# Two token tiles of q/k norms ahead of the S5 matrices, small S5 loads ahead of two weight blocks

## The diff under test

The small S5 loads and the gains q and k are issued before `w_last` and `weights(3)`. On VectorE tiles 0 and 1 of q and k are summed and normed before it reads the turned S5 matrices, tiles 2 and 3 after the S5 taps; the scratch of tiles 0 and 1 (`qn`) moves so that it overlaps nothing in use then. ScalarE's four roots are spread among its copies, and the first gate's copy stands before the last root. The functions `sums_qk`, `turned`, `rope` and `norm_qk` are moved up and otherwise unchanged.

```diff
-        qn = view(100, NT, 512)
+        qn = [view(126 + 2 * t, 512) for t in range(2)] + [view(100 + 2 * t, 512) for t in range(2)]
...
                 wait_reg(sp, pe_left, l + 1)
-                sp.dma_start(w_last, lay("w_in", l)[:, C_KS + CW:C_KS + 2 * CW + 24].rearrange("(k p) n -> p k n", p=P))\
-                  .then_inc(last_in, 16)
-                weights(3)
                 for i, name in enumerate(("s5_a_re", "s5_a_im")):
                     small(s5_in, sa[:, i, :], lay(name, l).rearrange("(t g) n -> (g n) t", g=2))
...
                 small(head_in, k_gain[:, :], lay("k_gain", l).partition_broadcast(P))
+                sp.dma_start(w_last, lay("w_in", l)[:, C_KS + CW:C_KS + 2 * CW + 24].rearrange("(k p) n -> p k n", p=P))\
+                  .then_inc(last_in, 16)
+                weights(3)
                 weights(4)
...
-                for g in TOKS[1]:
+                for g in TOKS[1][:3]:
                     evac(g)
-                for g in [("u", 0), ("u", 1)] + TOKS[2] + [("kc", 0), ("vc", 0)] + TOKS[3]:
+                qk_roots(0)
+                for g in TOKS[1][3:] + [("u", 0)]:
                     evac(g)
-                for t in range(NT - 1):
-                    qk_roots(t)
-                qk_roots(NT - 1)
+                qk_roots(1)
+                for g in [("u", 1)] + TOKS[2] + [("kc", 0), ("vc", 0)] + TOKS[3]:
+                    evac(g)
+                qk_roots(2)
+                evac_fill(0)
+                qk_roots(3)
                 act.wait_ge(ng_copied, NT)
                 act.activation(gsig.rearrange("p t n -> p (t n)"), gsig.rearrange("p t n -> p (t n)"), ACT.Tanh, scale=0.5)\
                    .then_inc(gsig_ready, 1)
-                for i in range(2):
-                    evac_fill(i)
+                evac_fill(1)
...
                 dve.sem_inc(lb_ready, 1)
+                if l == 0:
+                    dve.wait_ge(rope_done, 2)
+                dve.wait_ge(head_in, 32)
+                for t in range(2):
+                    sums_qk(t)
+                    norm_qk(t)
                 dve.wait_ge(s5_tr, 1)
                 dve.tensor_copy(cT[:, 0, :, :].rearrange("p b c -> p (b c)"), bank[:, S5B, 0:2 * P]).then_inc(s5_mat, 1)
...
                         r.then_inc(taps_ready, 1)
+                for t in range(2, NT):
+                    sums_qk(t)
+                    norm_qk(t)
...
-                if l == 0:
-                    dve.wait_ge(rope_done, 2)
-                dve.wait_ge(head_in, 32)
-                for t in range(NT):
-                    sums_qk(t)
-                    norm_qk(t)
                 dve.wait_ge(pj_done, GIDX[("tk", NT - 1)] + 1)
                 chunk_scan()
```

More of the change, by code:

```diff
@@ L789, in group @@
                     for k in range(GRP):
-                        r = pe.transpose(b[:, P * k:P * k + P], qn[:, t, P * k:P * k + P], ident[:, :])
+                        r = pe.transpose(b[:, P * k:P * k + P], qn[t][:, P * k:P * k + P], ident[:, :])
                 elif kind == "tk":
@@ L1509, in _, with sums_qk @@
                 dve.sem_inc(lb_ready, 1)
+                def sums_qk(t):
+                    if t < NT:
+                        rows, cols, width, src = slice(0, P), slice(16 * t, 16 * t + 16), D, raw[:, t, :]
+                        dve.wait_ge(pj_evac, GIDX[("tok", 5, t)] + 1)
+                    else:
+                        rows, cols, width, src = slice(0, NCMP), slice(64, 66), P, kcraw[0:NCMP, :]
+                        dve.wait_ge(pj_evac, GIDX[("cmp", 0)] + 1)
+                    do(TT(sq[rows, 0:width], src, src, ALU.mult))
+                    do(dve.tensor_reduce(qstat[rows, 0, cols], sq[rows, 0:width].rearrange("p (n d) -> p n d", d=DH),
+                                         AX.X, ALU.add))
+                    TS(qstat[:, 1, cols], qstat[:, 0, cols], 1.0 / DH, EPS, ALU.mult, ALU.add).then_inc(qk_mean, 1)
+                    dve.wait_ge(qk_root, t + 1)
+                    do(dve.reciprocal(qstat[:, 0, cols], qstat[:, 2, cols]))
@@ new lines, in turned @@
+                def turned(x, rows, col, slot):
+                    n = int(np.prod(x.shape[1:-1]))
+                    x1, x2 = x[..., 0:HALF], x[..., HALF:2 * HALF]
+                    tab = [y[rows, col, :] for y in (cost, sint)]
+                    for i in range(len(x.shape) - 2):
+                        tab = [y.unsqueeze(1) for y in tab]
+                    c, s = (y.broadcast_to(list(x1.shape)) for y in tab)
+                    tmp = [rtmp[rows, i, slot:slot + n, :] for i in range(4)]
+                    if len(x.shape) == 4:
+                        tmp = [y.rearrange("p (a b) d -> p a b d", a=x.shape[1]) for y in tmp]
+                    return x1, x2, c, s, tmp
@@ new lines, in rope @@
+                def rope(parts, rows, col):
+                    parts = [turned(x, rows, col, slot) for x, slot in parts]
+                    for x1, x2, c, s, tmp in parts:
+                        for i, (u, w) in enumerate(((x1, c), (x2, s), (x2, c), (x1, s))):
+                            link(TT(tmp[i], u, w, ALU.mult))
+                    link.sync()
+                    for x1, x2, c, s, tmp in parts:
+                        link(TT(x1, tmp[0], tmp[1], ALU.subtract))
+                        link(TT(x2, tmp[2], tmp[3], ALU.add))
+                    link.sync()
@@ new lines, in norm_qk @@
+                def norm_qk(t):
+                    r = qstat[:, 0, 16 * t:16 * t + 16]
+                    Q = qn[t].rearrange("p (g d) -> p g d", d=DH)
+                    K = raw[:, t, 512:1024].rearrange("p (b g d) -> p b g d", b=2, d=DH)[:, :, 0:2, :]
+                    rk = r[:, 8:16].rearrange("p (b g) -> p b g", b=2)[:, :, 0:2].unsqueeze(3).broadcast_to([P, 2, 2, DH])
+                    for j in range(KVH):
+                        link(TT(Q.rearrange("p (g j) d -> p g j d", j=KVH)[:, :, j, :],
+                                raw[:, t, 256 * j:256 * j + 256].rearrange("p (g d) -> p g d", d=DH),
+                                bc(r[:, GRP * j:GRP * j + GRP], DH), ALU.mult))
+                    do(TT(K, K, rk, ALU.mult))
+                    link(TT(Q, Q, mid(q_gain[:, :], 8), ALU.mult))
+                    do(TT(K, K, k_gain[:, :].unsqueeze(1).unsqueeze(1).broadcast_to([P, 2, 2, DH]), ALU.mult))
+                    rope([(Q, 0), (K, 8)], slice(0, P), t)
+                    dve.sem_inc(qk_ready, 1)
@@ L1597, in chunk_scan @@
                     TT(s5x[:, 1, :, 1:S5J], s5w[0][:, :, 0:n], s5w[2][:, :, 0:n], ALU.add).then_inc(states_ready, 1)
[L1599 to L1652, removed]
```

## The program it belongs to

```python
h = rmsnorm(x, norm_mix[l])
z = h @ w_in[l]
q, kc, vc, ks, vs, kw, vw, nsa_g, u, g_a, g_s = jnp.split(z, split_at, axis=-1)
o_a = nsa_mixer(q, kc, vc, ks, vs, kw, vw, nsa_g, positions, q_gain[l], k_gain[l], ...)
#   inside: rope_partial(rmsnorm(heads(q, 8), q_gain), pos), the same for ks and kw with k_gain
o_b = s5_mixer(u, s5_a_re[l], s5_a_im[l], s5_log_dt[l], s5_b_re[l], ..., s5_glu[l])
merged = jax.nn.sigmoid(g_a) * (o_a @ proj_nsa[l]) + jax.nn.sigmoid(g_s) * (o_b @ proj_s5[l])
x = x + merged @ w_out[l]
x = x + hier_moe(rmsnorm(x, norm_ffn[l]), ...)      # 32 experts, the longer half of the time
```

## The kernel as it stood

| | before |
|---|---|
| time, median of 3 runs (lowest to highest) | 2008.51 us (2006.98 to 2011.86) |
| profiled execution: time | 2007.55 us |
| its span | 2005.8 us |
| TensorE matmuls busy | 1712.3 us, 85% |
| VectorE busy | 567.3 us, 28% |
| ScalarE busy | 401.9 us, 20% |
| mean DMA rate | 247 GB/s |

### Profiler output for the unedited kernel

One profiled execution on the slowest core, in us unless ns is written; L12 is line 12 of the kernel. 1 busy time (PEld: TensorE's weight loads), 2 busy tenths in 40 slices (PEclk: granted clock), 3 DMA queues, 4 the chain that ended last, 5 costly groups with the idle time before them and its releaser, 6 DMA issues.

```text
span 2005.8 us, 21398 instructions
## 1 busy us (share of the span) xinstructions
PE 1712.3 (85%) x7534; PEld 811.0 (40%) x7534; DVE 567.3 (28%) x1748; ACT 401.9 (20%) x959; POOL 80.7 (4%) x153
## 2 busy tenths in 40 slices
PE   7969899999698778787899698999996988787877
PEld 6644344445333233332367343444452333232332
DVE  4753134524200000000356622345252000000003
ACT  2211334303111111101122113343031111111110
POOL 0000000000010000000000000000000000000000
PEclk9989899999799898999999798999997999998999
DMA  5720110152799999999929110102518999999996
GB/s 156 175 93 22 42 43 22 51 231 86 313 426 427 427 427 427 427 427 427 353 62 229 39 42 22 43 22 100 234 59 340 426 428 427 426 427 427 426 427 289
DMA packets 118707, 496.25 MB, mean 247 GB/s; under 512 B 40884, under 2 KB 77748, under 8 KB 93008
## 3 DMA queue, kind: packets, MB, share of 16 engines
q1 hardware_dynamic: 107968, 474.33, 59.4%
q0 software_dynamic: 8928, 16.39, 2.2%
q10 hardware_dynamic: 1712, 4.20, 0.5%
HBM read 488.99 MB, written 30.41 MB: 259 GB/s over the span
## 4 chain that ended last, share of the span: by engine, by line
PE 56%; DMA 31%; DVE 4%; ACT 4%; SPq 2%; issue 2%; POOL 0%; DVEq 0%; POOLq 0%; ACTq 0%
PE bank L1022 15%; PE bank L737 12%; DMA arena<-in_expert_up 12%; PE bank L716 11%; DMA arena<-in_expert_gate 8%; DMA arena<-in_expert_down 6%; PE bank L933 6%; PE bank L868 2%; DMA h<-in_expert_up 2%; PE bank L890 2%; PE bank L900 2%; PE bank L771 1%; SPq L573 1%; DMA h_rows<-h 1%; PE bank L853 1%
## 5 line engine op out<-in xcount | busy, mean ns | idle before, releaser
L1022 PE MATMUL bank<-arena 128*64 128x512 f32 x2240 | 604.7, 627 | 96.7 <-DMA arena<-in_expert_up 40.8
L1022 PEld LDWEIGHTS bank<-arena 128*64 128x64 f32 x2240 | 210.2, 144 | 367.2 <-issue 367.2
L737 PE MATMUL bank<-hT,arena 128*128 128x512 f32 x512 | 269.7, 625 | 46.2 <-ACT arena L1216 44.8
L1852 DVE TENSOR_TENSOR arena<-arena,bank 128x512 f32<-128x512 f32 x32 | 22.0, 688 | 840.2 <-PE bank L1022 840.2
L1022 PE MATMUL bank<-spare_slot,arena 128*64 128x512 f32 x320 | 155.6, 644 | 36.7 <-DMA arena<-in_expert_gate 14.3
L1022 PE MATMUL bank<-hT,arena 128*64 128x512 f32 x256 | 121.5, 631 | 28.9 <-DMA h<-in_expert_up 18.0
L737 PEld LDWEIGHTS bank<-hT,arena 128*128 128x128 f32 x512 | 84.6, 195 | 106.4 <-ACT arena L1216 55.2
L1022 PE MATMUL bank<-h,arena 128*64 128x512 f32 x256 | 121.8, 632 | 0.0
L933 PE MATMUL bank<-arena,hT 128*128 128x512 f32 x256 | 117.8, 612 | 4.2 <-DVE hT L1726 4.2
L716 PE MATMUL bank<-arena,hT 128*128 128x256 f32 (+1 forms) x512 | 115.5, 386 | 1.8 <-ACT h L1189 1.8
L1684 DVE TENSOR_REDUCE nbias<-bank 128x1 f32<-128x31 f32 (+4 forms) x192 | 63.4, 383 | 176.1 <-PE bank L871 95.9
(11 more groups left out here) (345 smaller groups left out, 1604.7 us busy)
## 6 DMA issues: line engine op xcount, KB each, us to landing
arena<-in_expert_gate SPq DMA_DIRECT2D x48, 2048.0 KB, 36.9
arena<-in_expert_down SPq DMA_DIRECT2D x48, 2048.0 KB, 38.9
arena<-in_expert_up SPq DMA_DIRECT2D x44, 2048.0 KB, 36.8
arena<-in_w_in SPq DMA_DIRECT2D x26, 1024.0 KB, 8.4
spare_slot<-in_expert_gate SPq DMA_DIRECT2D x8, 2048.0 KB, 30.8
hT<-in_expert_up SPq DMA_DIRECT2D x8, 2048.0 KB, 36.8
h<-in_expert_up SPq DMA_DIRECT2D x8, 2048.0 KB, 42.3
spare_slot<-in_expert_down SPq DMA_DIRECT2D x8, 2048.0 KB, 37.5
```

Of the source, the lines that this page charges most:

```text
L737: r = pe.matmul(bank[:, FB, :], lhs, rhs, start=(k == 0), stop=last)
L1022: r = pe.matmul(dst[CAP * e:CAP * e + CAP, :], moving[:, k, CAP * e:CAP * e + CAP], slot_of(first + e)[:, k, cols], start=(k == 0), stop=( ...
L1852: TT(hid, silu, bank[:, 3, :], ALU.mult).then_inc(act_ready, 1)
```

## Measured

Change in run time: -1.1%.

| | kernel before | changed kernel |
|---|---|---|
| time, median | 2009.63 us (2006.98 to 2011.86, 4 runs) | 1985.43 us (1983.15 to 1988.32, 4 runs) |
| profiled execution: time, span | 2007.55 us, 2005.8 us | 1988.32 us, 1986.6 us |
| TensorE matmuls busy | 1712.3 us | 1714.8 us |

The ratio is 0.9889, 95% interval 0.9877 to 0.9902: 22.3 us less (0.0111 of 2009.63); the two medians lie 24.2 us apart. The profiled execution was the slowest of the four, so its span is only 19.2 us shorter. No engine does less work (ScalarE has four table loads more and is busy for 407.0 us instead of 401.9); the gain is waiting time of TensorE.

The account below looks back on a forecast made before the run. TensorE sets the pace, its worst wait a queue of orders on ScalarE. Terms: 38.5 + 1.75 - 3 - 2 - 10 = 25 us less; predicted 1983.5 us, range 1972 to 1993.

Parts of the forecast that it names:

- The 17 us waits and the slow matmuls behind them: TensorE, each layer: waits for the first gate's copy, then slow matmul pairs; 34.0 + 4.5 us at stake.
- The norms fit into VectorE's idle time: VectorE: tiles 0 and 1, 7.2 us each, fit idle time of 5.11 and 10.27 us, plus slack later.
- Each of the four roots waits some 7 us for VectorE: ScalarE, before the first gate's copy: four token tiles' roots each wait some 7.02 us for VectorE.
- The gate's copy ahead of the last root leaves 1.5 us: Second gate: a table load (1.28 us) and the copy in front of it remain, about 1.5 us a layer.
- In layer 1 the first root delays the second `u` group: Layer 1: the first root holds ScalarE, and so the second u group, costing about 2 us.
- Late weight block: Small loads put first delay the last weight block; new TensorE stall, about 8 us in layer 0, perhaps 2 in layer 1.
- its bound of "about 2015 us": Slower only if the late block stalls TensorE over 20 us in each layer, about 2015 us; chance of slower 0.02.
- Nothing later takes the gain back: The expert stage starts when the mixer lets it, so shifts carry to the end.
- 1.75 us: TensorE, an old wait that goes away with the new order of loads, a gain of 1.75 us.

## Review

### Why the prediction held, and where its terms were off

The forecast was 1983.5 us, faster with a chance of 0.95; the kernel took 1985.43 us. The main cause is the one it named: VectorE norms q and k of two token tiles while it would stand idle before the turned S5 matrices, so two roots and not four are left on ScalarE when the projections end. With that part alone (two tiles normed early and their two roots moved up on ScalarE; loads and the first gate's copy as before) the kernel took 1976.5 us against 2007.97, ratio 0.9846 (0.9824 to 0.9867), and TensorE's wait before the second gate fell from 17.0 to 1.09 us in each layer. Point by point:

- **The 17 us waits and the slow matmuls behind them, 34.0 + 4.5 us, go.** Right. The waits are 0.47 us in the changed kernel, and the pairs of matmuls behind them take 1.13 us.
- **The norms fit into VectorE's idle time.** Right. They take 14.4 us a layer, more than one gap, and the rest comes out of slack. In the kernel before VectorE stood 5.11 us (layer 0) and 10.27 us (layer 1) for the first turned matrices, and, which the prediction did not count, 5.05 us for the next ones in each layer. The S5 taps (the matrices' last step on VectorE) are still ready in time, by about 113 us in layer 0 of the changed kernel, needed at 121.28: the groups of TensorE that need them start without a wait in both layers.
- **Each of the four roots waits some 7 us for VectorE.** Right for three. The first sum was ready at 101.5, but its root ran only at 110.10, behind ScalarE's copies of the last projections, and VectorE stood still for it (rows below this list).
- **The gate's copy ahead of the last root leaves 1.5 us, for a table load and the copy.** Too much: 0.47 us. The load (1.28 us, at 122.06) is done while ScalarE waits 6.79 us for the gate, so it was no term. The prediction also left open how the two cures share the gain. They stand in for each other: the copy moved alone gave 17.6 us (1989.25 us, ratio 0.9906) and left a wait of 8.77 us at the turned q and k; behind early norms it is worth 0.6 us a layer in the trace, below what the times resolve.
- **In layer 1 the first root delays the second `u` group (a projection group behind those of tile 1) by 2 us.** Wrong: no such wait came in either layer. With three banks a group waits for the copy of the group three before it; the first copy behind the first root is that of the group two before the second `u` group, which it does not need. Where the roots do hold ScalarE too long, with the loads in their old order, the wait is 2.7 to 3.0 us, in layer 0 alone, at the third group of tile 2.
- **Late weight block, 8 us in layer 0 and 2 us in layer 1.** Mechanism right, size wrong, and the largest miss: stalls of 11.82 and 3.15 us, and 2.5 to 3 us more behind each at a granted clock near 0.6, 20.5 us in all where 10 were put. The block was issued at 31.95 and not at 30.5 (the prediction's own rows give 10.04 + 38.6 - 16.96 = 31.7) and took 7.5 us to land and not 4.5; `weights(3)` was issued 0.6 us behind it, and no run shows whether that slowed it. The prediction also charged the slow clock to the old waits but not to the new ones. With the loads' order changed alone the kernel took 2025.45 us, 16.7 us more than before (2006.82); with it put back in the changed kernel, 1974.16 us, ratio 0.9834 (0.9813 to 0.9856), some 11 us less than the changed kernel. In the traces of these last two the compress step, counted from the first turned h, lies 9.5 and 6.9 us apart in the two layers; why the times show only 11 of these 16.4 us stays open. The new order did not help the early norms either: the S5 work in front of them started at 49.61 instead of 39.94 in layer 0, since ScalarE's share of it stands behind the copy of the group that waited for the block. By the prediction's own terms its bound of "about 2015 us" for stalls of 20 us a layer is 1983.5 + 30 = 2013.5 us.
- **Nothing later takes the gain back.** Right: of the 19.2 us in the trace, 4.9 + 12.4 us stand at the compress step of the two layers, and the other stages, experts included, add 1.9 us.

The kernel before has the first root 8.6 us behind its sum. The first row is ScalarE's; the second, of VectorE's waits up to 330 us, gives us in total, times and the longest:

```profile
110.10 0.22 ACT L1210 ACTIVATE qstat<-qstat 128x16 f32<-128x16 f32 x1
...
DVE qstat L1612 <- ACT qstat L1210: 10.8, 5, 8.8
```

In layer 1 the longest is 8.85 us. So a rival cure is open: the first root ahead of the last copies, with VectorE's order as it was. No run tried it. By these rows it could take up to 8.6 us off each 17 us wait (an estimate), so the early norms are shown to be enough for the gain, but not that all of it needs them.

So the mechanism was right, but the closeness of the total is in part luck: a term of 2 us that did not come and about 1 us a layer too much at the gate stood against 10 us too little for the loads. In the terms of the trace, 34.0 + 4.5 + 1.75 us went, and 20.5 + 0.9 us came; 18.8 us, against 19.2 in the spans and 22.3 in the times. The 3.5 us between are not explained, and they too brought the measured time nearer to the forecast.

### What to carry to other kernels

When an engine that sets the pace waits for a copy, look at what stands ahead of that copy in the copying engine's list, and then at what those orders wait for: here a short copy stood behind four roots, three of them each behind 7.2 us of another engine's work, and the cure was to do part of that work in a gap 40 us earlier. Look at the first of them too: it had stood ready for 8.6 us. Two cures of one wait must not be added; time each alone. Here the early norms alone gave 30.9 us, the early copy alone 18.9, and both together, with the loads as before, 33.3. Before small loads are put ahead of a large one, compare the time at which the large one would land (issue of everything ahead of it, plus its landing time) with the time at which it is first read, and charge the slow matmuls behind a stall as well as the stall.

### What the runs showed of the hardware

- **Small loads cost issue time, not bandwidth.** Eleven loads, 333 KB in all as the profile counts them, kept SyncE's queue busy from 9.49 to 31.8 us; one of 64 KB (c_re) took 7.07 us to issue, and the next of the same size 0.42 us. From 18 to 27 us the DMA engines were busy for a share of 0.08 and moved 2 GB/s.
- **A table load that is hidden costs nothing.** ScalarE loads the table before it waits for the data (122.06 for a copy at 130.13). Where it is exposed it costs its own 1.28 us and no more in these rows: the load at 130.75 is followed by the root at 132.04. The Trainium skill (ScalarE: Activation LUTs, section What ACT_TABLE_LOAD costs) has 1283 ns for the load, which agrees, and about 1380 ns of drain with it, of which these rows show nothing; the measurement decides.
- **A stall of 3.15 us was long enough for the clock to fall.** The granted clock was 0.84 over the stall in layer 1 and 0.57 over the 6.7 us behind it, so the stall was paid nearly twice. With the loads in their old order TensorE has two more such stalls, in layer 0: one of 2.96 us, in the kernel that has only the early norms, was followed by a clock of 0.63 (70.1 to 74 us), and one of 2.69 us, in the changed kernel with the loads put back, by a clock of 1.00 (70.9 to 74 us). These rows do not say from what length on the clock falls.
